# From the merge to the network: sums of squares with tokens on partitions, opening slabs split early, two opening tiles chunk by chunk

### What is the reference?

```python
def rmsnorm(x, g):
    y = xf * lax.rsqrt(jnp.mean(xf * xf, axis=-1, keepdims=True) + NORM_EPS)
    return (y * g).astype(x.dtype)

def first_block(x, ...):
    h = x
    for l in range(DEPTH):                                  # DEPTH = 2
        u = rmsnorm(h, attn_norm[l])
        h = h + hybrid_mixer(u, ...)                        # opens with u @ w_in, ends with merged @ w_o
        u = rmsnorm(h, mlp_norm[l])
        h = h + jnp.square(jax.nn.relu(u @ w_up[l])) @ w_down[l]
    return rmsnorm(h, final_norm)

def hybrid_layer(x, ...):                                   # the second block, twice
    h = x @ w_in
    ...
```

### Which lines change?

The sum of squares of each chunk moves in between the tiles of `w_o`: the squared chunk is the stationary operand and two columns of ones are moved, so that the sums of 512 tokens lie on 128 partitions in four columns. Root and reciprocal run on 128x4. VectorE then spreads the result to 128x512 and four transposes put it on all partitions in PSUM, where the network's block reads it. The table of the square root is loaded early. The network's first two slabs are split in the merge, for which the high and low halves of `WC` are laid out slot by slot. The low parts of `u` are divided between GpSimd (even chunks) and VectorE (odd chunks). In the network (both halves) and in the opening projections of both blocks, the first two tiles of the first slab are computed together, chunk by chunk.

```diff
@@ -207,7 +207,8 @@
             return raw, hi, lo
-        WC = weight_room("c", 39096, 2, SLOT)
+        WC_split = place("w_split_c", 39096 + 2 * SLOT, 2, 2, SLOT, dt=F32R)
+        WC = place("raw_c", 39096, 2, SLOT), WC_split[:, :, 0, :], WC_split[:, :, 1, :]
         WF = weight_room("f", 39096, 2, split_at=(34760, 43192))
         W2 = weight_room("d", 39880, 2)
@@ -315,6 +316,61 @@
                 m = nc.tensor.matmul(ps[:, b, :], ones, sq[:, c % 4, :], start=(c == 0), stop=(c == DC - 1))
                 m.then_inc(full[b] if c == DC - 1 else S["sq_used"], 1)
+        RSTD = ps[:, 7, :]
+        by_token = small[:, 44:44 + TB]
+        flat = place("flat", 19400, TB, P)
+        def token_sum(pe, b, c, sq):
+            for tb in range(TB):
+                m = nc.tensor.matmul(ps[:, b, 2 * tb:2 * tb + 2], sq[:, tb * P:(tb + 1) * P], ones[:, 0:2],
+                                     start=(c == 0 and tb == 0), stop=(c == DC - 1), skip_group_check=True)
+            return m
+        def token_root(act, jobs, name):
+            act.wait_ge(*read_of(jobs, name))
+            nc.scalar.activation(by_token, by_token, ACT.Sqrt).then_inc(S["root"], 1)
+        def token_inverse(dve, jobs, name, own):
+            b = bank_filled(dve, jobs, name)
+            nc.vector.tensor_scalar(by_token, ps[:, b, 0:2 * TB:2], 1.0 / D, 1e-6, ALU.mult, ALU.add).then_inc(read[b], 1)
+            dve.wait_ge(S["root"], 1)
+            dve.wait_ge(*own.up(nc.vector.reciprocal(by_token, by_token)))
+            nc.vector.tensor_copy(flat[:, :, :], by_token.unsqueeze(2).to_broadcast([P, TB, P])).then_inc(S["spread"], 1)
+        def token_turn(pe, last_read):
+            pe.wait_ge(S["spread"], 1)
+            pe.wait_ge(*last_read)
+            for tb in range(TB):
+                m = nc.tensor.transpose(RSTD[:, tb * P:(tb + 1) * P], flat[:, tb, :], ident)
+            m.then_inc(S["turned"], 1)
+        normed = place("normed", 13256, DC, L)
+        def apply_and_low(dve, gain):
+            for c in range(DC):
+                nc.vector.scalar_tensor_tensor(normed[:, c, :], h[:, c, :], prm[:, gain + c:gain + c + 1], RSTD, ALU.mult, ALU.mult)\
+                  .then_inc(S["normed"], 1)
+                if c % 2 == 0 and c > 0:
+                    low_part(dve, nc.vector, c - 1, S["u_lo_dve"])
+            low_part(dve, nc.vector, DC - 1, S["u_lo_dve"])
+        def low_part(eng, ops, c, done):
+            eng.wait_ge(S["u_hi"], c + 1)
+            ops.tensor_tensor(u_lo[:, c, :], normed[:, c, :], u_hi[:, c, :].bitcast(F32), ALU.subtract).then_inc(done, 1)
+        def wait_low(pe, c):
+            pe.wait_ge(S["u_lo_dve" if c % 2 else "u_lo"], c // 2 + 1)
         def norm_root(act, jobs, name, r):
             act.wait_ge(*read_of(jobs, name))
             nc.scalar.activation(r, r, ACT.Sqrt).then_inc(S["root"], 1)
@@ -467,16 +523,18 @@
                 def _(pe, jobs=jobs):
                     norm_sum(pe, jobs, "sum", four)
-                    def tile(i, t):
-                        w_hi, w_lo = (w.rearrange("p (k c) -> p k c", c=256)[:, :, t % 2 * P:(t % 2 + 1) * P]
-                                      for w in (WA_hi[:, i % 3, :], WA_lo[:, i % 4, :]))
-                        b = bank_to_fill(pe, jobs, ("t", t))
+                    def tile(i, *ts):
+                        bs = [bank_to_fill(pe, jobs, ("t", t)) for t in ts]
                         for c in range(DC):
-                            if t == 0:
+                            if ts[0] == 0:
                                 pe.wait_ge(S["u_lo"], c + 1)
-                            m = product3(ps[:, b, :], w_hi[:, c, :], w_lo[:, c, :], u_hi[:, c, :], u_lo[:, c, :],
-                                         c == 0, c == DC - 1)
-                        m.then_inc(full[b], 1)
+                            for b, t in zip(bs, ts):
+                                w_hi, w_lo = (w.rearrange("p (k c) -> p k c", c=256)[:, c, t % 2 * P:(t % 2 + 1) * P]
+                                              for w in (WA_hi[:, i % 3, :], WA_lo[:, i % 4, :]))
+                                m = product3(ps[:, b, :], w_hi, w_lo, u_hi[:, c, :], u_lo[:, c, :], c == 0, c == DC - 1)
+                                if c == DC - 1:
+                                    m.then_inc(full[b], 1)
                     def values(i, s):
                         w_hi, w_lo = (w.rearrange("p s (k c) -> p k s c", c=256)
@@ -505,7 +563,10 @@
                             values(i, VPAIR.index(i))
                         for t in (2 * k, 2 * k + 1):
                             if k < S1_V and t < N_QK:
-                                tile(i, t)
+                                if t == 0:
+                                    tile(i, 0, 1)
+                                elif t > 1:
+                                    tile(i, t)
                                 if t == 1:
                                     b = bank_to_fill(pe, jobs, "ik_sum")
                                     pe.wait_ge(S["ik_squared"], 1)
@@ -941,8 +1002,10 @@
             jobs.plan_body([(w, q, j) for q in range(2) for w in ("gate", "branch") for j in range(3)], DC // 2)
             for n in range(DC):
                 jobs.plan(("wo", n))
-            jobs.plan("sum")
+                if n == 1:
+                    jobs.plan("sum")
             N_C = N_MERGE + N_WO
+            AHEAD = 2
             def merge_last(j):
@@ -967,6 +1030,11 @@
                 @block.tensor
                 def _(pe, jobs=jobs):
+                    def chunk_sum(pe, c):
+                        b = bank_to_fill(pe, jobs, "sum") if c == 0 else jobs.at["sum"][0]
+                        pe.wait_ge(S["squared"], c + 1)
+                        token_sum(pe, b, c, four[:, c % 4, :]).then_inc(full[b] if c == DC - 1 else S["sq_used"], 1)
                     for b in range(8):
                         pe.sem_inc(full[b], 1)
                         pe.sem_inc(read[b], 1)
@@ -994,7 +1062,11 @@
                         if n % 2 == 0:
                             pe.wait_ge(S["w_lo"], N_MERGE + n // 2 + 1)
                         dense_tile(pe, jobs, ("wo", n), WC, n // 2, n % 2, S["m_lo"] if n == 0 else None, x=(m_hi, m_lo), first=1)
-                    norm_sum(pe, jobs, "sum", four)
+                        if n > 0:
+                            chunk_sum(pe, n - 1)
+                    chunk_sum(pe, DC - 1)
+                    token_turn(pe, read_of(jobs, max((jobs.at["wo", n][1], ("wo", n)) for n in range(DC)
+                                                     if jobs.at["wo", n][0] == 7)[1]))
                 @block.scalar
                 def _(act, jobs=jobs):
@@ -1016,13 +1088,29 @@
                                                  ACT.Copy).then_inc(S["m_hi"], 1)
                             act.wait_ge(landed[1], it * 32 + 16 * (q + 2))
                             split_w_hi(act, WC, 1, None, SLOT)
+                    nc.scalar.activation(small[:, 40:41], ones[:, 0:1], ACT.Sqrt)
+                    def squares(*chunks):
+                        for c in chunks:
+                            act.wait_ge(S["h_ready"], c + 1)
+                            if c >= 4:
+                                act.wait_ge(S["sq_used"], c - 3)
+                            nc.scalar.activation(four[:, c % 4, :], h[:, c, :], ACT.Square).then_inc(S["squared"], 1)
                     for k in range(2, N_WO):
                         act.wait_ge(landed[k % 2], 16 * ((N_MERGE + k) // 2 + 1))
                         b, n, _ = jobs.at["wo", 2 * (k - 2) + 1]
                         act.wait_ge(full[b], n)
                         split_w_hi(act, WC, k, None, SLOT)
-                    norm_squares(act, True, four)
-                    norm_root(act, jobs, "sum", rstd)
+                        squares(2 * k - 4, 2 * k - 3)
+                    squares(4)
+                    act.wait_ge(S["ahead"], 16 * AHEAD)
+                    for k in range(AHEAD):
+                        split_w_hi(act, WF, k, None)
+                    squares(5, 6, 7)
+                    token_root(act, jobs, "sum")
                 @block.vector
                 def _(dve, jobs=jobs):
@@ -1064,7 +1152,10 @@
                         dve.sem_inc(S["h_ready"], 1)
                         if n in (1, 3):
                             split_w_lo(dve, WC, n // 2, N_MERGE + n // 2 + 3, SLOT)
-                    norm_inverse(dve, jobs, "sum", own, 1, rstd)
+                        if n == 5:
+                            for k in range(AHEAD):
+                                split_w_lo(dve, WF, k, N_C + k + 1)
+                    token_inverse(dve, jobs, "sum", own)
             close_block()
@@ -1097,10 +1188,21 @@
                         pe.sem_inc(read[b], 1)
                     pe.sem_inc(S["slab_used"], 1)
                     with pe.Fori(0, 2) as hf:
-                        for t in range(HF):
+                        pe.wait_ge(S["w_lo"], hf * NS + 1)
```

(46 more changed lines are left out.)

### What did one profiled run look like?

One profiled execution on the slowest core, in us unless ns is written; L12 is line 12 of the kernel. 1 busy time (PEld: TensorE's weight loads), 2 busy tenths in 40 slices (PEclk: granted clock), 3 DMA queues, 4 the chain that ended last, 5 costly groups with the idle time before them and its releaser, 6 DMA issues. The chain is left out here.

```text
span 3699.5 us, 55952 instructions
## 1 busy us (share of the span) xinstructions
PE 3437.6 (93%) x22888; PEld 2768.4 (75%) x22888; DVE 1671.9 (45%) x2569; ACT 1345.4 (36%) x2022; POOL 943.5 (26%) x607
## 2 busy tenths in 40 slices
PE   6999998999899899989997999899997998989997
PEld 4777786888677768868885768898885767888885
DVE  4787334403149753442222466454423266454323
ACT  4646322313246452232222453343322444243322
POOL 2425000444243240024442332131101333221100
PEclk9999999999999899999998999899998999999999
DMA  3210221222222012212222200112221200022221
GB/s 123 92 35 26 85 98 69 102 92 93 90 80 80 1 49 97 97 69 97 97 91 85 93 12 3 70 47 100 93 103 53 91 23 3 26 77 100 96 102 46
DMA packets 38659, 266.73 MB, mean 72 GB/s; under 512 B 4784, under 2 KB 5040, under 8 KB 7472
## 3 DMA queue, kind: packets, MB, share of 16 engines
q1 hardware_dynamic: 38448, 263.74, 20.2%
HBM read 261.63 MB, written 2.10 MB: 71 GB/s over the span
## 5 line engine op out<-in xcount | busy, mean ns | idle before, releaser
L1166 POOL TENSOR_TENSOR w_lo_f<-raw_f,w_hi_f 128x2048 fp32r<-128x2048 f32 x64 | 295.8, 4622 | 911.6 <-ACT w_hi_f L361 911.6
L373 PE MATMUL ps<-u_hi,w_hi_d 128*128 128x512 f32 (+1 forms) x768 | 289.8, 377 | 6.7 <-POOL u_lo L2515 5.6
L375 PE MATMUL ps<-u_hi,w_lo_d 128*128 128x512 f32 (+1 forms) x768 | 286.9, 374 | 0.0
L374 PE MATMUL ps<-u_lo,w_hi_d 128*128 128x512 f32 (+1 forms) x768 | 286.8, 373 | 0.0
L367 DVE TENSOR_TENSOR w_lo_d<-raw_d,w_hi_d 128x2048 fp32r<-128x2048 f32 x66 | 153.6, 2328 | 266.7 <-ACT w_hi_d L361 266.2
L373 PE MATMUL ps<-u_hi,w_hi_f 128*128 128x512 f32 x512 | 204.5, 399 | 33.2 <-DVE u_lo L351 33.2
L361 ACT ACTIVATE w_hi_f<-raw_f 128x2048 fp32r<-128x2048 f32 x64 | 122.4, 1913 | 264.4 <-PE ps L375 249.6
L373 PE MATMUL ps<-u_hi,w_hi_a 128*128 128x512 f32 x432 | 174.9, 405 | 31.5 <-POOL u_lo L351 31.4
L374 PE MATMUL ps<-u_lo,w_hi_f 128*128 128x512 f32 x512 | 202.9, 396 | 0.0
L375 PE MATMUL ps<-u_hi,w_lo_f 128*128 128x512 f32 x512 | 202.5, 396 | 0.0
L373 PE MATMUL ps<-hid_hi,w_hi_f 128*128 128x512 f32 x512 | 201.7, 394 | 0.0
(11 more groups left out here) (398 smaller groups left out, 8559.9 us busy)
## 6 DMA issues: line engine op xcount, KB each, us to landing
raw_d<-in_w SPq DMA_DIRECT2D x70, 1024.0 KB, 4.8
raw_f<-in_w SPq DMA_DIRECT2D x64, 1024.0 KB, 4.8
raw_c<-in_w SPq DMA_DIRECT2D x40, 1088.0 KB, 5.0
raw_a<-in_w SPq DMA_DIRECT2D x36, 1024.0 KB, 5.0
raw_p<-in_w SPq DMA_DIRECT2D x24, 1024.0 KB, 4.9
wo_raw<-in_w SPq DMA_DIRECT2D x4, 1024.0 KB, 5.9
cst<-in_cst SPq DMA_DIRECT2D x1, 2112.0 KB, 8.0
h<-in_x SPq DMA_DIRECT2D x8, 256.0 KB, 4.5
```

Of the source, the lines that this page charges most:

```text
L373: nc.tensor.matmul(out, w_hi, x_hi, start=start, stop=False)
L374: nc.tensor.matmul(out, w_hi, x_lo, start=False, stop=False)
L375: return nc.tensor.matmul(out, w_lo, x_hi, start=False, stop=stop)
L1166: nc.gpsimd.tensor_tensor(WF[2][:, k % 2, :], WF[0][:, k % 2, :], WF[1][:, k % 2, :].bitcast(F32), ALU.subtract).then_inc(S["w_lo"], 1)
```

### How long did it take before?

| what | value |
|---|---|
| median of 3 runs | 3699.36 us (3690.43 to 3701.58) |
| profiled execution | 3701.34 us, its span 3699.5 us |
| TensorE matmul busy | 3437.6 us, 93% of the span |
| VectorE, ScalarE, GpSimd busy | 1671.9, 1345.4, 943.5 us |
| GpSimd low part of a network slab (L1166), 128x2048 | 4622 ns each, 64 times |
| starts of successive matmuls of 512 columns in a running tile of `w_o` | 0.228 us apart |
| the same, in the network's first 3.5 us (634.7 to 638.2 us) | 0.43 us apart |
| first three tiles of `w_o` in layer 1, as their evictions start | 575.15, 578.94, 584.43 us |
| last `w_o` matmul started, eviction of the last tile | 611.46 us, 611.89 to 612.58 us |
| square of one chunk on ScalarE (L308) | 0.63 us |
| apply, high part, low part on VectorE of one chunk of `u` | 0.74, 0.63, 0.68 us |
| chunks of the network's first tile | about 1.27 us apart, the last one begins at 643.02 us |

### What was expected?

TensorE was taken to bound the kernel, standing still at the seam on the norm's chain. The seam's 5 us and the openings' 3 to 4 us were summed to 8 us faster: 3691 us, range 3679 to 3703.

### Faster or slower?

Run time stayed within half a per cent, down by 0.3%.

The changed kernel takes 3685.07 us in the median, where the kernel before takes 3697.99 us in the same comparison. The ratio is 0.997 with a 95% interval from 0.9961 to 0.9978, so it is faster by 8 to 14 us. One of the changed kernel's 19 executions took 11174 us at a granted clock of 0.41 and does not count in the ratio. The range and the direction of the prediction held. Its terms did not all hold, and that is what the rest is about.

The account below looks back on a forecast made before the run.

Parts of the forecast that it names:

- The openings: Opening projections of both blocks: pairs hide waits for low parts; 3 to 4 us left after the index norm's cost.
- the seam's stages: Merge to network: 15 us saved per layer, much given back inside w_o; 2 to 3 us per layer left, 5 in all.
- the square of the index norm: Block one's openings: the square now follows both tiles at once and costs 1.8 us per layer.
- The network's opening: After the last w_o tile: first two network tiles end 22.5 us later where 37.5 stood, 15 us saved per layer.
- the tail from the last w_o tile to the end of the transposes: Seam: last chunk's eviction, square, sum, root, reciprocal, spread and four transposes follow w_o, about 5.5 us.
- The loss inside w_o: Between w_o tiles: six chunk sums of 1 us each, and TensorE stalls 2.8 us twice, after tiles 1 and 3.
- the slower side: Stalls and narrow sums lower TensorE's clock, 1.7 us each for six tiles in two layers: 3712 us; slower by over 0.3%, 0.06.
- The third network slab: Network: both tiles of a pair ending together makes this slab about 1 us late.

Follow-up runs that it names:

- the seam alone: Changed kernel with the opening projections of both blocks put back to one tile after the other, seam still changed; 3690.41 us against 3697.4, ratio 0.9984.
- the changed kernel's repetition: Changed kernel, unchanged, traced and timed again on one chip with the kernel of before; 3680.15 us against 3693.1, ratio 0.9966.

### Why the prediction's range held while two of its terms did not

**The main cause.** The kernel became 11 to 13 us faster (ratio 0.997, medians 12.9 us apart) because the opening projections of both blocks compute their first two tiles together, chunk by chunk. With only these pairs put into the old kernel it took 3685.08 us against 3697.4 (ratio 0.9959, interval 0.9942 to 0.9975), as fast as with the whole change, and the four opening stages shrank by 12.9 us, where the whole change shrank them by 12.6 and, in a second trace, 13.4. The large rebuilding of the norm between merge and network nearly cancels itself in its stages: 7.7 us per layer saved in the network, 6.8 to 7.3 lost in the merge.

**In the sum, luck helped.** The forecast of 8 us was 5 short. The openings brought 9 us more than forecast and the seam's stages 4 us less (1.3 instead of 5), and these two misses partly cancelled, so the total came closer than either term.

**The openings, forecast at 3 to 4 us, brought 12.6: the term that was mis-sized.** The prediction took TensorE's listed waits for low parts, less the first of each layer, as what the pairs could hide: 4 or 5 us in block one (31.4 less twice 13.8 is 3.8) and 3 in block two. Block two's share was misread too: its first matmuls wait for a slab's low part, so all 4.9 us listed, the longest wait of 2.0 with them, lie inside the first tiles. These rows of the old kernel's first opening (TensorE's timeline) show what listed waits miss:

```profile
43.24 0.79 PE L373 MATMUL ps<-u_hi,w_hi_a 128*128 128x512 f32 x1
...
44.93 0.80 PE L373 MATMUL ps<-u_hi,w_hi_a 128*128 128x512 f32 x1
...
50.00 0.50 PE L373 MATMUL ps<-u_hi,w_hi_a 128*128 128x512 f32 x1 [0.72 <-POOL u_lo L351]
...
51.23 0.50 PE L373 MATMUL ps<-u_hi,w_hi_a 128*128 128x512 f32 x1 [0.27 <-POOL u_lo L351]
...
52.47 0.50 PE L373 MATMUL ps<-u_hi,w_hi_a 128*128 128x512 f32 x1 [0.27 <-POOL u_lo L351]
```

Each of these starts a chunk of three matmuls. The last ones are 1.24 us apart where three matmuls need 0.69 (3 x 0.228), so 0.55 us is lost and 0.27 is listed. A matmul's row lasts 0.39 us while the next one may start after 0.23, and a wait is counted only from the end of that row. The earlier chunks are 1.69 us apart, 0.4 more than three matmuls at the half clock need (3 x 0.43), and no wait is listed at all. The two tiles and the index norm's sum together took 17.6 us before (41.64 to 59.20) and 14.8 after (40.56 to 55.31); in layer 2 it was 17.6 and 14.6. Block two's first two tiles took 17.0 us before and 12.8 after in its first layer, 16.8 and 13.9 in its second, where the old kernel's wait of 1.98 us was also followed by 3.4 us at the half clock. The four differences add up to 12.9 us. The cost forecast for the square of the index norm, which ScalarE makes from the first tiles and TensorE sums right behind them, 1.8 us per layer, was over-sized too: the listed wait is 0.8, and the two tiles' end to the next matmul grew by about 1.0 (1.5 us instead of 0.5).

**The network's opening, forecast to shrink from 37.5 to 22.5 us after the last w_o tile, did:** 37.7 to 22.6. It was read from distances between starts of chunks, not from listed waits. That two tiles together keep TensorE busy from the first chunk on was right. The exact size is partly luck: up to the network's first matmul it took 8.9 us where 9.8 was summed (the tail from the last w_o tile to the end of the transposes 4.7 instead of 5.5), and the two tiles took 13.8 where 12.6 was, as the half clock lasted 5.7 us (starts 0.43 us apart until 642.8) and cost 2.8 us instead of 1.7.

**The loss inside w_o, forecast at 6 us of sums and two stops of 2.8, 11.6 in all, was 14.6 per layer.** Sums (six of 0.95 us) and stops (2.78 and 2.69) came about as forecast, 11.2 us together. The other 3.4 us are the mechanism that the prediction had named only for the slower side and put at nothing in its sum, a clock that falls inside w_o: after each stop TensorE ran at the half clock (1.2 GHz, granted clock 0.50 to 0.53) for 3.4 to 3.7 us, which costs 1.7 us. The prediction had blamed stops and narrow sums alike and spoken of six such tiles in two layers; there were four, all behind stops. Its price for that case, 3712 us, does not follow from its terms either: six times 1.7 us on top of 3691 is 3701, and 3712 would take about twelve such tiles. With the sums one tile further back, so that no stop is left, the kernel took 3662.74 us against 3697.4 (ratio 0.99), the merge stages were 9.7 to 9.9 us shorter than in the changed kernel, and matmuls right behind a narrow sum ran at the full clock. The Trainium skill, in "TensorE: Matmul & The Clock Gate", section "Why this matters for your kernels", advises against idle gaps beyond a certain length between bursts of matmuls; the trace agrees that a gap can lower the clock: stops of 2.69 and 2.78 us, each with a narrow sum behind it, were followed by starts 0.43 us apart. The same page (section "Wait — 56ns, not 53.3ns?") gives 426.7 ns between starts of 512 columns on the slow clock, which the 0.43 us here matches, and 215.7 ns on the fast one, where this kernel's matmuls are 0.228 us apart; the sums here go by the measured distance.

**The third network slab was forecast to come about 1 us late and was not.** Its low part was ready at 661.1 us, and TensorE's matmuls start 0.23 us apart before and after that. Net, the seam was forecast at 5 us in two layers. By the stages' times in two pairs of traces it is between 1.3 faster and 2.8 slower, the latter with 4 us of the first merge's own wandering in it. By the times of the seam alone (3690.41 against 3697.4, ratio 0.9984) it is 3 to 9 us faster, part of which its trace puts into stages that it doesn't touch. So 8 us was the right direction, but by an openings term under a third of its measured size and a seam term that the stages' times don't show.

### What carries over to other kernels?

Size a wait by the distance between starts of the work around it, against the distance in a running stretch: where instructions overlap, the listed idle time held half of the loss or none of it. When independent work is slipped into a dense run of matmuls, ask when its last input is ready behind everything ahead of it on the producing engine; one tile more of distance turned a change of 13 us into one of 35. A stop of TensorE can cost itself and then the restart: here 2.75 us became 4.5.

### What was not expected of the hardware?

- A stop of 2.7 to 2.8 us between dense tiles, with a narrow sum of 0.95 us behind it, was followed by TensorE at the half clock for 3.4 to 3.7 us, four times of four, and again at all eight such stops in the traces of the changed kernel's repetition and of the seam change alone; the same eight fp32 passes of two columns between dense tiles without a stop never were. In the old kernel a stop of 1.98 us with no narrow sum near was followed by the half clock too, one of 1.55 us was not.
- The clock moves unchanged stages by several us between executions: the same 940 matmuls of an attention stage took 117.5 us at a granted clock of 0.99 and 124.1 at 0.92. Differences below 6 us in such stages explain nothing, while the merge and network stages of the kernel before repeated within 0.1 us in two traces. Even that is no bound: with only the opening projections changed, layer 1's merge, its code as before, took 249.1 us instead of 245.3.
